# Expert rows gated as they leave PSUM, and second choices added to first by an accumulating DMA

## What was changed

The gates are computed ahead of the first expert: GpSimd does the small sums, ScalarE the exponentials and VectorE the reciprocal. ScalarE stores them to a new DRAM table, with one number for each token and choice. For each expert GpSimd gathers the 128 slots' gates from it by an indirect DMA of 4 bytes a slot, and the copy out of PSUM takes them as its scale. At the end SyncE loads only the first-choice rows; for each tile, once they have landed, GpSimd issues a DMA that reads the second-choice rows and adds them into the same SBUF rows. ScalarE's weighting (`weight_rows`) and VectorE's addition (`add_rows`) are gone. The rows of the two DRAM tables are renumbered, so that row 5p + n holds the token in partition p of tile n, and the second page begins at row 640 instead of 1024.

```diff
@@ -42,7 +42,7 @@
     EPS = 1e-5
     CAP = P
     MORE = (2 * TOK) // CAP
-    PAGE = 1024
+    PAGE = TOK
     NA = 2 * 6
     RP0 = CB
     RPW = 64
@@ -125,6 +125,7 @@
         h2_dram = dram("h2_rows", (TOK, D))
         x1_dram = dram("x1_rows", (NS, D))
         y_dram = dram("expert_rows", (2 * PAGE, D))
+        gate_dram = dram("gate_of_choice", (2 * PAGE, 1))
 
 
         x_nat = g1[:, :].rearrange("p (t d) -> p t d", t=NT)
@@ -222,6 +223,12 @@
         nbias = small[:, 64:66]
         eps = small[:, 66:67]
         x1_sum = small[:, 68:68 + NT]
+        slot_gate = small[:, 8:8 + NE]
+        over_gate = small[:, 8 + NE:9 + NE]
+        gexp = uni[:, 9340:9340 + NG * NT]
+        d12 = uni[:, 9360:9360 + NT]
+        gate_sum = uni[:, 9380:9380 + 2 * NT].rearrange("p (t a) -> p t a", t=NT)
+        gate_den = uni[:, 9370:9370 + 2 * NT].rearrange("p (a t) -> p a t", a=2)
         moe_sum = small[:, 74:74 + NT]
         neg_mean = small[:, 80:80 + NT]
         sq_sum = small[:, 86:86 + NT]
...
@@ -451,6 +457,10 @@
 
 
         OUT_BANK = [2 * ((n + 1) % 2) for n in range(NT)]
+
+        def choice_rows(rows_of, c, n):
+
+            return dap(rows_of, (c * PAGE + n) * D, [[NT * D, P], [1, D]])
 
         def out_rows(t):
             return outs["y_prompt"][0] if t == NT - 1 else outs["y_sample"][0][t * P:(t + 1) * P, :]
@@ -644,17 +654,14 @@
             sp.dma_start(fin_v[:, 2, :], dap(ins["ln2_g"], 0, [[0, P], [1, D]])).then_inc(s_fv, 16)
             sp.dma_start(fin_v[:, 3, :], dap(ins["ln2_b"], 0, [[0, P], [1, D]])).then_inc(s_fv, 16)
             sp.wait_ge(s_olo, NE)
-            sp.wait_ge(s_slot, 1)
             sp.wait_ge(s_rows_all, 1)
             sp.wait_ge(s_yst[0], 16 * (NE // 2))
             sp.wait_ge(s_yst[1], 16 * (NE // 2 - 1))
             sp.wait_ge(s_yl, 32)
-            for n, t in enumerate(T_ORDER):
+            for n in range(NT):
                 if n == 2:
                     sp.wait_ge(s_xg, NT)
-                for c in range(2):
-                    r0 = c * PAGE + t * P
-                    sp.dma_start(fin_y[:, n, c, :], y_dram[r0:r0 + P, :]).then_inc((s_fy, s_fy2)[c][n], 16)
+                sp.dma_start(fin_y[:, n, 0, :], choice_rows(y_dram, 0, n)).then_inc(s_fy[n], 16)
             for h in range(2):
                 sp.wait_ge(s_finl, h + 1)
                 cut_ = slice(h * CH, (h + 1) * CH)
@@ -721,10 +728,25 @@
                 load_bias(g, 2, 0)
                 load_bias(g, 1, 2)
                 load_bias(g, 0, 3)
-            for n, t in enumerate(T_ORDER):
+            for n in range(NT):
 
                 pool.wait_ge(s_h2, n + 1 if n < NT - 1 else H2)
-                pool.dma_start(h2_dram[t * P:(t + 1) * P, :].rearrange("p (k c) -> p k c", k=KD), h2_held[n]).then_inc(s_h2s[n], 16)
+                pool.dma_start(choice_rows(h2_dram, 0, n).rearrange("p (k c) -> p k c", k=KD), h2_held[n]).then_inc(s_h2s[n], 16)
+            G = nc.gpsimd
+            pool.wait_ge(s_one, NT)
+            G.memset(small[:, 8:9 + NE], 0.0).then_inc(s_d12, 1)
+            G.tensor_tensor(gexp.rearrange("p (t a) -> p t a", t=NT), logits[:, :, 0:NG],
+                            g_top[:, :, 0:1].to_broadcast([P, NT, NG]), ALU.subtract).then_inc(s_d12, 1)
+            G.tensor_tensor(d12, e_top[:, :, 1], e_top[:, :, 0], ALU.subtract).then_inc(s_d12, 1)
+            pool.wait_ge(s_d12, 5)
+            g4 = gexp.rearrange("p (t a) -> p t a", t=NT)
+            G.tensor_tensor(gate_sum, g4[:, :, 0:2], g4[:, :, 2:4], ALU.add).then_inc(s_d12, 1)
+            pool.wait_ge(s_d12, 6)
+            G.tensor_tensor(gate_den[:, 0, :], gate_sum[:, :, 0], gate_sum[:, :, 1], ALU.add).then_inc(s_d12, 1)
+            pool.wait_ge(s_d12, 7)
+            G.tensor_tensor(gate_den[:, 1, :], d12, gate_den[:, 0, :], ALU.mult).then_inc(s_d12, 1)
+            pool.wait_ge(s_d12, 8)
+            G.tensor_tensor(gate_den[:, 1, :], gate_den[:, 0, :], gate_den[:, 1, :], ALU.add).then_inc(s_d12, 1)
             for n in range(NT):
                 pool.wait_ge(s_h2s[n], 16)
             pool.wait_ge(s_xn, NT)
@@ -735,9 +757,18 @@
                 pool.indirect_dma_start(home, None, h2_dram, bass.IndirectOffsetOnAxis(ap=col, axis=0),
                                         bounds_check=TOK - 1, oob_is_err=False).then_inc(s_hg[b], 16)
 
-            def store_rows(c):
+            def gather_gates(c):
+
                 if c == 0:
                     pool.wait_ge(s_lc, 2)
+                    pool.wait_ge(s_gd, 16)
+                if c >= 2:
+                    pool.wait_ge(s_gc[c % 2], 16 * (c // 2))
+                pool.indirect_dma_start(slot_gate[:, c:c + 1], None, gate_dram,
+                                        bass.IndirectOffsetOnAxis(ap=list_d[:, c:c + 1], axis=0),
+                                        bounds_check=2 * PAGE - 1, oob_is_err=False).then_inc(s_gc[c % 2], 16)
+
+            def store_rows(c):
                 pool.wait_ge(s_ya, c + 1)
                 pool.indirect_dma_start(y_dram, bass.IndirectOffsetOnAxis(ap=list_d[:, c:c + 1], axis=0), y_sb[:, c % 2, :], None,
                                         bounds_check=2 * PAGE - 1, oob_is_err=False).then_inc(s_yst[c % 2], 16)
@@ -750,12 +781,17 @@
                                         bounds_check=4 * PAGE - 1, oob_is_err=False).then_inc(s_yl, 16)
 
             for c in range(1, NE + 4):
+                if c == 3:
+                    for early in range(2):
+                        gather_gates(early)
                 if c < NE:
                     if c >= 2:
                         pool.wait_ge(s_hgt, c - 1)
                     gather(c, c % 2, list_s[:, c:c + 1])
                     if c == 1:
                         nc.gpsimd.memset(small[:, 102:103], 0.0).then_inc(s_gi, 1)
+                if 3 <= c <= NE:
+                    gather_gates(c - 1)
                 if 4 <= c < NE + 3:
                     store_rows(c - 4)
             for h in range(2):
@@ -773,6 +809,8 @@
                         pool.wait_ge(s_ovc, i + 1)
                     pool.indirect_dma_start(hg[:, 1, :], None, h2_dram, bass.IndirectOffsetOnAxis(ap=over_col[:, 0:1], axis=0),
                                             bounds_check=TOK - 1, oob_is_err=False).then_inc(s_ovg, 16)
+                    pool.indirect_dma_start(over_gate, None, gate_dram, bass.IndirectOffsetOnAxis(ap=over_col[:, 1:2], axis=0),
+                                            bounds_check=2 * PAGE - 1, oob_is_err=False).then_inc(s_gc[0], 16)
                     with pool.If(more > 0):
                         pool.wait_ge(s_ya, i + (NE + 2))
                     pool.indirect_dma_start(y_dram, bass.IndirectOffsetOnAxis(ap=over_col[:, 1:2], axis=0), y_sb[:, 1, :], None,
@@ -780,6 +818,10 @@
                     pool.wait_ge(s_ovs, 16 * i + 16)
 
             nc.gpsimd.memset(small[:, 102:103], 0.0).then_inc(s_rows_all, 1)
+            for n in range(NT):
+
+                pool.wait_ge(s_fy[n], 16)
+                pool.dma_start(fin_y[:, n, 0, :], choice_rows(y_dram, 1, n), accum_op=ALU.add).then_inc(s_fy2[n], 16)
             pool.wait_ge(s_pre, 16 * (NT - 1))
             for n, t in enumerate(T_ORDER[:-1]):
                 pool.wait_ge(s_fin, n + 1)
@@ -1082,15 +1124,19 @@
                     act.wait_ge(s_xn, NT)
                 if c >= 2:
                     act.wait_ge(s_yst[b], 16 * (c // 2))
-                nc.scalar.activation(y_sb[:, b, :], PS[:, 6:8, :].rearrange("p a n -> p (a n)"), ACT.Copy).then_inc(s_ya, 1)
+                act.wait_ge(s_gc[b], 16 * (c // 2 + 1))
+                nc.scalar.activation(y_sb[:, b, :], PS[:, 6:8, :].rearrange("p a n -> p (a n)"), ACT.Copy,
+                                     scale=slot_gate[:, c:c + 1]).then_inc(s_ya, 1)
 
             def last_y_copy():
 
+                gate = slot_gate[:, NE - 1:NE]
+                act.wait_ge(s_gc[1], 16 * (NE // 2))
                 act.wait_ge(s_yst[1], 16 * (NE // 2 - 1))
                 act.wait_ge(s_y0, 1)
-                nc.scalar.activation(y_sb[:, 1, 0:CH], PS[:, 2, :], ACT.Copy).then_inc(s_ya, 1)
+                nc.scalar.activation(y_sb[:, 1, 0:CH], PS[:, 2, :], ACT.Copy, scale=gate).then_inc(s_ya, 1)
                 act.wait_ge(s_y, NE)
-                nc.scalar.activation(y_sb[:, 1, CH:D], PS[:, 3, :], ACT.Copy).then_inc(s_ya, 1)
+                nc.scalar.activation(y_sb[:, 1, CH:D], PS[:, 3, :], ACT.Copy, scale=gate).then_inc(s_ya, 1)
 
             expert_whi(0, 0)
             h2_copy(NT - 2)
@@ -1100,10 +1146,16 @@
             h2_copy(NT - 1)
             logits_copy(NT - 1)
 
+            nc.scalar.activation(small[:, 100:101], eps, ACT.Tanh)
             expert_whi(1, 0)
-            expert_whi(1, 1)
+            act.wait_ge(s_d12, 3)
+            nc.scalar.activation(gexp, gexp, ACT.Exp).then_inc(s_d12, 1)
+            nc.scalar.activation(d12, d12, ACT.Exp).then_inc(s_d12, 1)
             normed(NT - 2)
             normed(NT - 1)
```

(69 more changed lines are left out.)

## The computation

```python
def _hier_moe(h, wg, bg, we, be, w_exp_in, w_exp_out):
    t = h.reshape(-1, shape[-1])
    g_prob = softmax(t @ wg + bg)                    # 4 groups
    g_p, g_idx = top_k(g_prob, 1)
    e_prob = softmax(logits of the 4 experts of group g_idx)
    e_p, e_idx = top_k(e_prob, 2)
    w = g_p * e_p / sum(e_p)                         # two gates for each token
    ids = g_idx * 4 + e_idx
    gate = sum(one_hot(ids, 16) * w[..., None], axis=1)
    hid = einsum("nd,edf->nef", t, w_exp_in)         # w_exp_in (16, 1024, 512)
    a, up = split(hid, 2)
    act = silu(a) * up * gate[:, :, None]
    return einsum("nef,efd->nd", act, w_exp_out)     # w_exp_out (16, 256, 1024)
# around it, with alpha = 2 ** 0.25:
x = layer_norm(alpha * x + gf * _hier_moe(x * (1 + cf) + sf), ln2_g, ln2_b)
```

## The kernel as it stood

| | us |
|---|---|
| median of 3 runs | 552.54 (552.12 to 552.65) |
| span of the profiled execution | 550.5 |
| PE busy | 509.6 (93%) |
| DVE busy | 437.4 (79%) |
| ACT busy | 273.5 (50%) |
| POOL busy | 98.9 (18%) |

### Its profile

The page is one execution under the profiler, slowest core; times in us unless marked ns, Lnnn a source line. Parts: engine busy times, 40 slices in busy tenths (PEclk is TensorE's granted clock), DMA queues, the critical chain, the costliest instruction groups (busy, mean ns, idle before and its releaser), DMA issues.

```text
span 550.5 us, 8091 instructions
## 1 busy us (share of the span) xinstructions
PE 509.6 (93%) x3137; PEld 421.5 (77%) x3138; DVE 437.4 (79%) x703; ACT 273.5 (50%) x378; POOL 98.9 (18%) x114
## 2 busy tenths in 40 slices
PE   4999999999999997999999999999999999998670
PEld 1579999997799995777787788877888888886220
DVE  3217899989798803998559879989999999996984
ACT  2336412002031313997712224767888888884373
POOL 0005800003000001232000000212624242312201
PEclk9999999999999999999999999999999999999786
DMA  8997995729876551228188209989999999998667
GB/s 298 387 386 242 232 349 184 240 79 279 320 245 233 173 134 41 59 60 230 41 298 340 89 39 338 422 321 397 387 391 388 375 384 370 375 310 311 252 190 157
DMA packets 56831, 142.36 MB, mean 259 GB/s; under 512 B 8375, under 2 KB 17138, under 8 KB 50904
## 3 DMA queue, kind: packets, MB, share of 16 engines
q1 hardware_dynamic: 44792, 119.06, 60.3%
q0 software_dynamic: 9120, 20.80, 12.9%
q10 hardware_dynamic: 2880, 1.98, 1.2%
HBM read 129.71 MB, written 20.20 MB: 272 GB/s over the span
## 4 chain that ended last, share of the span: by engine, by line
PE 64%; DVE 18%; issue 7%; DMA 5%; ACT 3%; SPq 1%; DVEq 0%; POOL 0%; ACTq 0%; POOLq 0%
PE PS L1861 9%; PE PS L1863 9%; PE PS L1862 9%; PE PS L1959 8%; PE PS L1960 8%; PE PS L1964 8%; DVE PS L1391 2%; DMA uni<-in_w_ada 2%; PE PS L2266 2%; DMA g<-x_rows 2%; DVE w_lo L1525 2%; PE PS L2380 2%; DVE uni L1407 2%; ACT uni L948 1%; PE PS L2194 1%
## 5 line engine op out<-in xcount | busy, mean ns | idle before, releaser
L1861 PE MATMUL PS<-w_hi,act_hi 128*128 128x512 f32 x244 | 98.7, 405 | 0.9 <-DVE act_lo L1619 0.9
L1959 PE MATMUL PS<-act_hi,w_hi 128*128 128x320 f32 x320 | 97.6, 313 | 0.2 <-issue 0.2
L1960 PE MATMUL PS<-act_lo,w_hi 128*128 128x320 f32 x320 | 96.3, 309 | 0.0
L1863 PE MATMUL PS<-w_hi,act_lo 128*128 128x512 f32 x244 | 95.4, 391 | 0.0
L1862 PE MATMUL PS<-w_lo,act_hi 128*128 128x512 f32 x244 | 95.2, 390 | 0.0
L1281 DVE SCALAR_TENSOR_TENSOR uni<-raw,uni 128x512 f32<-128x512 f32 x112 | 75.1, 743 | 0.0
L1964 PE MATMUL PS<-act_hi,w_lo 128*128 128x320 f32 x320 | 72.9, 309 | 0.0
L1959 PEld LDWEIGHTS PS<-act_hi,w_hi 128*128 128x128 f32 x320 | 60.1, 188 | 4.2 <-issue 3.2
L1960 PEld LDWEIGHTS PS<-act_lo,w_hi 128*128 128x128 f32 x320 | 60.1, 188 | 0.0
L803 ACT ACTIVATE w_hi<-raw 128x2048 fp32r<-128x2048 f32 x14 | 26.4, 1915 | 58.5 <-PE PS L1964 48.3
L1861 PEld LDWEIGHTS PS<-w_hi,act_hi 128*128 128x128 f32 x244 | 45.9, 188 | 11.8 <-issue 1.9
(11 more groups left out here) (285 smaller groups left out, 934.2 us busy)
## 6 DMA issues: line engine op xcount, KB each, us to landing
raw<-in_w_ada SPq DMA_DIRECT2D x20, 1024.0 KB, 7.6
raw<-in_w_expert_in SPq DMA_DIRECT2D x16, 1024.0 KB, 11.8
uni<-in_w_expert_out SPq DMA_DIRECT2D x15, 1024.0 KB, 11.1
raw<-in_w_in SPq DMA_DIRECT2D x12, 1024.0 KB, 8.3
g<-in_w_expert_in SPq DMA_DIRECT2D x8, 1024.0 KB, 12.0
uni<-expert_rows SPq DMA_DIRECT2D x10, 512.0 KB, 7.2
uni<-in_w_ada SPq DMA_DIRECT2D x4, 1024.0 KB, 14.5
raw<-in_w_out SPq DMA_DIRECT2D x4, 1024.0 KB, 6.2
```

The costliest lines, as they stand in the source:

```text
L1861: T.matmul(out, lh, rh, start=first, stop=False)
L1863: return T.matmul(out, ll, rh, start=False, stop=last)
L1959: T.matmul(out, a, h_hi[:, k, sl], start=f, stop=False)
L1960: T.matmul(out, a, h_lo[:, k, sl], start=False, stop=False)
```

## Expected

The prediction took the tail from 513.96 us to be bound by a chain changing engines (PE, ScalarE, VectorE). No gain, +2.0 us for the serial step and 0 us for the gates gave 554.5 us, range 551.2 to 557.5.

## Measured

Run time went up by 1.3%.

The changed kernel takes 559.18 us (median of 4 runs, 558.81 to 560.44), the kernel before 552.33 us beside it: 1.3% slower, ratio 1.0133 with a 95% interval of 1.0115 to 1.0152. The direction was as forecast; the size, 6.8 us, is more than three times the 2.0 us of the sum and lies outside the range.

The account below looks back on a forecast made before the run.

Parts of the forecast that it names:

- the 2.0 us of the sum: Whole kernel: 0 us gained from removed work, +2.0 us from the accumulating transfer's wait, 0 us for the gates computed early.
- The serial step: Last stage: each first-choice tile must land before GpSimd's accumulating transfer; first gated product at 525.7 instead of 523.71 us, +2.0 us.
- the later sums would stay ahead of VectorE: Last stage: accumulating transfers after the first follow in a row and should stay ahead of VectorE; no time added.
- the gain on the third tile: Last stage: accumulates land in 4 us, PE's third tile finds the higher clock, about 1.8 us back, 550.7 us; faster 0.20.
- the removed work was off the path: Last stage: five ScalarE weightings of 1.15 us and five VectorE additions of 1.28 us, little on the path; 0 us gain.
- The gates ahead of the first expert: Ahead of the last stage: early gates and sixteen small gathers hidden under PE work; 0 us, up to 1 us of risk.

## Looking back

### Why the prediction was wrong in size

**What made the kernel slower.** The main cause is the last stage: adding the second choices by an accumulating DMA that may start only when the first choices have landed. With the gates applied where they are now, but both pages loaded at once and added by VectorE, the kernel took 1.0031 times the kernel before (1.0005 to 1.0057), against 1.0133 with the accumulating step. 1.33% of 552.3 us are 7.3 us (the medians lie 6.8 us apart), and (1.0133 - 1.0031) x 552.3 = 5.6 us of them are this step's (3.9 to 7.4 us by the two intervals). Two mechanisms carry it, the accumulate's pace and the wait. In three kernels that leave the second choices out of the sum, the ratio was 1.0078 with plain copies in place of accumulates behind the same wait, 1.0109 with accumulates issued without the wait, and 1.0037 with neither. The accumulate's part is clear of noise by these ratios (0.72% of the kernel's time, 0.26 to 1.18, without the wait). The wait's is at the edge of it (0.41%, 0.00 to 0.82, with plain copies), and rests on the traces, where the first gating, VectorE's multiplication of the first tile's rows, comes 10.37 us after the first load's issue behind the wait and 7.82 us after it without.

**The serial step was foreseen, but mis-sized; this is the step that failed.** The prediction took 6.0 us from issue to landing, plus 1 us for sharing with the loads, and so 10.5 us from the first load's issue to the first gating; the trace shows 12.04 us. Of the 1.5 us between them, 0.3 us are the first load, which landed after 3.66 us instead of 3.38, 0.45 us pass between its landing and GpSimd's issue, a term that was put at nothing, and 0.8 us are the accumulating transfer, 7.9 us from its issue to the gating. The prediction had set 523.5 us for 517.34 + 6.0 = 523.3, and so 7.2 us with the sharing. With the other loads held back until the first sum had landed, the first accumulate took 6.0 us. But the second accumulate of that same kernel took 6.0 us too, issued while plain loads still moved 373 to 422 GB/s; so sharing the DMA engines is not shown to be what makes the 7.9 us. The Trainium skill says of transfers from different engines, on the page "DMA: Bandwidth & Descriptors", section "Issuing engines are not separate DMA queues", that they run on the same 16 DMA engines "and interleave with each other". The first 6.0 us and the 7.9 us would agree with it; the second 6.0 us shows no slowing by it.

The first gated product came 5.2 us late in the two profiles (528.94 against 523.71 us), where 2.0 us were forecast. 1.65 us of that is the first load's own issue (515.61 against 513.96 us), which the sum took as unmoved; 0.9 us of it was there at the first instruction that the change touches, and 0.6 us lies in GpSimd's stores of expert rows. The other 3.6 us are in the stage, by 13.3 us from that issue to the product instead of 9.75 us, where the prediction had 11.75. The step that followed, that the later sums would stay ahead of VectorE, missed by little: VectorE waited 0.90 us for the second tile's, while the PE was still busy with the first tile.

**What the accumulate costs the DMA engines** was not in the sum at all. Three stretches of the changed kernel (start:end us, length, busy time of each engine, granted PE clock, DMA share, GB/s):

```profile
core 0: us, PE busy (x) PEld busy (x) DVE busy (x) ACT busy (x) POOL busy (x), PEclk, DMA share, GB/s
...
519.00:523.60 4.60, 4.60 (x11) 1.71 (x9) 0.12 (x1) 0.00 (x0) 2.94 (x4) 1.00 1.03 382
524.00:528.90 4.90, 0.00 (x0) 0.00 (x0) 1.23 (x2) 0.00 (x0) 1.10 (x2) 1.00 1.04 206
528.94:532.50 3.56, 3.56 (x5) 1.57 (x6) 1.53 (x4) 0.00 (x0) 0.00 (x0) 0.52 1.07 211
```

The engines are fully busy in all three, but move 382 GB/s while the plain loads run and 206 to 211 GB/s in accumulates. Five accumulates of 512 KB (2.6 MB at 208 GB/s are 12.6 us) thus take the DMA engines as long as ten plain loads (5.2 MB at 416 GB/s, 12.6 us); the change still makes five plain loads ahead of them. For ReduceScatter, a reduction between cores whose additions the DMA engines do, the Trainium skill, page "Collectives: The Full Stack", section "The bandwidth ceiling: the fold count and why AG ≠ RS ≠ AR", says that the add is slow not by its arithmetic but because it "needs **two source reads**", and gives it about half of AllGather's rate. Half is what this trace shows; that the second read is the reason here too, no run isolates.

**The PE's clock was a term that the sum left out.** It waited 5.27 us for the first gated tile, and its granted clock in the stretch after that is 0.52: the first tile's four products took 3.68 us, where eight had taken 3.60 us at a clock of 1.00 before. A clock of 0.52 is about the lower level, 1.2 GHz, and 1.00 the higher, 2.4 GHz. Both occur in the last stage of the kernel before (start:end us, length, PE busy, clock, DMA share, GB/s):

```profile
core 0: us, PE busy (x), PEclk, DMA share, GB/s
...
523.71:527.31 3.60, 3.60 (x9) 1.00 1.03 416
529.93:533.55 3.62, 3.62 (x4) 0.54 0.00 0
```

The lower clock moved rather than came on top: in the kernel before it met the third tile (3.62 us), in the changed one that tile took 1.98 us at a clock of 1.00. From the first gated product to the last VectorE pair both kernels need about the same, 18.80 and 18.94 us. This is the gain on the third tile that the prediction named as a possible way to a faster kernel; it did occur, and the first tile took it away again.

**That the removed work was off the path** held, for ScalarE and for VectorE. With the five weightings gone and the additions kept on VectorE, the stage from the first load to the last VectorE pair took 28.43 us, against 28.55 us. In the kernel with no additions at all, both pages loaded at once and the second choices left out, the third tile's products still began 6.22 us after the first tile's (533.35 - 527.13 us), just as in the kernel before (529.93 - 523.71) and in the one with the additions on VectorE (532.08 - 525.86). That kernel's stage took 26.41 us, 2.0 us less than 28.43, but 1.6 us of that is the clock of the third tile, which took 1.98 us at 1.00 instead of 3.59 us at 0.54, and 0.4 us lies ahead of the first product, which came when the PE was through with its residual products. Whether the missing additions led to the higher clock is not shown, and the measured times give no gain by them: 1.0037 (1.0008 to 1.0066) against 1.0031 (1.0005 to 1.0057). Against the kernel before, the changed kernel's stage of 32.27 us is 3.7 us longer.

**The gates ahead of the first expert were counted as hidden**, and between the router and the last expert's last product the changed trace is only 0.09 us longer. But the kernel with both pages loaded at once and added by VectorE, which has all the rest of the change, still took 0.3% more, 1.7 us with an interval of 0.3 to 3.1 us. Its last stage is as long as before, so this lies ahead of the first load; in its trace the stretch from the router to the last product is 1.7 us longer than in the kernel before (169.6 against 167.9 us). Its waits of 372 to 512 us (what waited, on what: us in total, times, longest us) hold a candidate, ScalarE waiting for expert weights:

```profile
ACT act_hi L1100 <- DMA uni<-in_w_expert_out: 3.3, 3, 1.4
```

Such a wait, of 1.8 to 4.2 us, stands in the profiles of all five kernels run besides, but in neither that of the changed kernel nor that of the kernel before. Whether the sixteen gathers of gates cause it was not isolated, and it remains open. So do the 0.83 us between the last VectorE pair and the end of the span.

### What to carry to other kernels

An addition moved from an engine to an accumulating DMA isn't free because the engine is: count its bytes at the rate that accumulates show in the trace (here 206 to 211 GB/s against 416), and add the full latency of a second transfer wherever it must wait for the first. Where that transfer feeds the first work of a stage, look too at the clock at which the PE resumes. And ask how much slack the old path had: the rows could come 2.5 us later here before the PE waited for them. When two terms of such a sum may overlap, measure them in all four combinations, and compare the times of several runs beside the traces: the traces here put 4.1 us on the wait alone, the measured ratios 0.41% (2.3 us), at the edge of noise.

### What the runs showed of the hardware

- Accumulating DMAs kept the 16 DMA engines as busy as plain ones (share 1.04 against 1.03) at half the bytes: 206 GB/s in the changed kernel against 416 GB/s in the kernel before. This was so for additions into SBUF. The output stores, which add into DRAM, moved up to 216 GB/s.
- GpSimd's issue of one accumulating transfer of 512 KB took 0.86 us in the changed kernel, that of a plain copy of the same size 0.53 us (medians of five each).
- An accumulating transfer of 512 KB that had the DMA engines to itself took 6.0 us from issue to the work it released, at a DMA share of 0.57 and 88 GB/s, so it was not limited by the engines' pace.
- After an idle stretch of 5.27 us the PE's granted clock was 0.52. After one of 2.01 us, ahead of the first tile with plain copies behind the wait, it was 0.54, but after one of 1.82 us, with accumulates and no wait, 1.00. After one of 2.62 us, ahead of the third tile, it was 0.54 in the kernel before, but 1.00 in the changed kernel, with the same eight products ahead of it. The runs do not explain that difference.
